# FoX attention: TensorE multiplies constants into an unused bank during two waits

## The chip, the cores and the metric

The kernel runs on one core of one Trainium2 chip, as one launch. The metric is the device time of the launch in microseconds; lower is better.

## The reference

One decoder block over 1024 tokens and 16 meta tokens of width 1024, in float32:

```python
h = _rmsnorm(hres, norm1_gain[l])
proj = jnp.matmul(h, w_in[l])
fq, fk, fv, flog, sq, sk, sv, ga, gb = jnp.split(proj, cuts, axis=-1)
...
o_a = _fox_attention(_pad_front(fq), _pad_front(fk), _pad_front(fv), _pad_front(log_f))
o_b = _swa_attention(_pad_front(sq), _pad_front(sk), _pad_front(sv), swa_sinks[l], slopes)
mix = jax.nn.sigmoid(ga) * jnp.matmul(o_a, w_fox_out[l]) + jax.nn.sigmoid(gb) * jnp.matmul(o_b, w_swa_out[l])
hres = hres + jnp.matmul(mix, w_out[l])
h2 = _rmsnorm(hres, norm2_gain[l]).reshape(B * L, D_MODEL)
hres = hres + _moe(h2, ...).reshape(B, L, D_MODEL)
```

`_fox_attention` is the part around the change: 8 heads of width 64, causal, blocks of 128 queries; the scores are `q k / 8 + F_i - F_j` with F the running sum of the log forget gates, then a softmax over the keys and the product with v. The mixture of experts (`_moe`) sends each token to 4 of 32 experts.

## The kernel before

The kernel is a chain of blocks (`nc.Block()`); in each of them every engine has its own program, and no engine goes on to the next block before all have left the last. The order is: norm and projections (to about 494 us), attention (FoX, then sliding window), output projections and router (from about 827 us), experts (from about 1070 us to the end). The large products split each f32 operand into two fp32r parts and make three passes (`three_passes`, L276 to L278); products in attention are plain f32 matmuls, and the profile shows each of those as two instructions with a weight load each.

The attention block works on 64 FoX units, `att`: 8 heads of 8 query tiles each, in the order 7, 0, 6, 1, 5, 2, 4, 3. Unit u needs, on TensorE: `scores(u)` (L1062; qT as weights, 66 rows, against up to 1040 key columns, into `score_buf[u % 2]`: banks 0 to 2, or banks 3 and 4), `turn(u, j)` (L1070; transposes of the probabilities against the identity into bank 5 or 6) and `value_products(j)` (L1085; 128x64 weights of V, into one half of bank 7). On VectorE: `softmax_front(u)` (L941 to L947: mask, row maximum, its negative) and `normalise(u)` (L956, L959). On ScalarE: `exponential(u)` (L858) and the copies of the turned probabilities (L907); ScalarE and VectorE also split the weights of the next block by rows (`split_hi_row`, L227, first at unit 3).

TensorE's program is in the order in which it is written: `scores(0)`, `scores(1)`, and then for each u `scores(u + 2)`, the turns of u and the value products of u - 1. Three waits set the pace at the start. `scores(0)` waits for head 0's kT and qT (`s_kq`), which SyncE loads first in this block, once the last stores of the block before have landed. `scores(u)` for u >= 2 waits until `exponential(u - 2)` has read the same buffer (`s_exp`). The turns of u wait for `normalise(u)` (`s_norm`). Behind kT and qT, SyncE's queue has the masks (`dist`), V, head 1's kT and qT and four weight transfers (`load_sub`, L201).

`cst` holds, from the first block on, the identity, an upper triangle of ones and a square of ones, 128 columns each; `ident` is its first part. Bank 5 is first written in this block by the first turn, at u = 0.

Of the kernel before, what the change touches and what calls it, by code (L numbers as in the profile page):

```python
# [22 lines left out]
P = 128  # L23
# [66 lines left out]
def block_kernel(nc, x, meta_tokens, norm1_gain, w_in, b_forget, fox_q_gain, fox_k_gain, swa_q_gain,  # L90
# [32 lines left out]
    with ctx:  # L123
        def sb(stack, name, shape, dt=f32):
            return stack.enter_context(nc.sbuf_tensor(name, shape, dt))
# [6 lines left out]
        def bank(b):  # L132
            return psum[:, b, :]
# [5 lines left out]
        cst = sb(ctx, "cst", list(CONST_SHAPES[0]))  # L139
        ident, tri_incl, ones = (cst[:, i * P:(i + 1) * P] for i in range(3))  # L140
# [27 lines left out]
        def chunk_subs(w, rows, cols):  # L168

            first = len(subs)  # L170
            for r0 in range(0, rows, HK * P):
                subs.append([(w[r0:r0 + HK * P, c:c + n].rearrange("(k p) n -> p k n", p=P), at, n)
                             for c, n, at in cols])
            return first, len(subs) - first, sum(n for _, n, _ in cols)
# [28 lines left out]
        def sub_width(n):  # L203
            return sum(w for _, _, w in subs[n])
# [53 lines left out]
        def slot(m):  # L258
            return (N0 + m) % RING
# [10 lines left out]
        def expert_lo(dve, m):  # L270
            dve.wait_ge(m_hi, m + 1)
            dve.tensor_tensor(wlo[slot(m)][:, :, :], raw[slot(m)][:, :, :],
                              whi[slot(m)][:, :, :].bitcast(f32), ALU.subtract).then_inc(m_lo, 1)

        def three_passes(pe, dst, x_hi, x_lo, w_hi, w_lo, first, last):
            pe.matmul(dst, x_hi, w_hi, start=first, stop=False)  # L276
            pe.matmul(dst, x_hi, w_lo, start=False, stop=False)  # L277
            return pe.matmul(dst, x_lo, w_hi, start=False, stop=last)  # L278
# [443 lines left out]
        def key_blocks(h, i):  # L722

            return [(b * P, P, b) for b in range(i + 1)] + [(META_AT, NM, META)]
# [10 lines left out]
        for _, blocks in att_jobs:  # L735
            pv_count.append(pv_count[-1] + min(2, len(blocks)))
# [38 lines left out]
        with ExitStack() as st:  # L775
# [46 lines left out]
            with nc.Block() as block:  # L822
# [220 lines left out]
                def _(pe):  # L1043
                    def scores(u):
                        h, i = att[u]
                        if i == ORDER[0]:
                            pe.wait_ge(s_kq[h % 2], 16 * 2 * (h // 2 + 1))
                        if u >= 2:
                            pe.wait_ge(s_exp, u - 1)
                        S = score_buf[u % 2]  # L1050
                        rows, keys = slice(0, AUG), kT[h % 2]
                        q = qT[h % 2][rows, i * P:(i + 1) * P]
                        runs = []
                        at = 0
                        for c, n, _ in key_blocks(h, i):
                            if runs and runs[-1][0] + runs[-1][2] == c and at % NC and n == P:
                                runs[-1][2] += n
                            else:
                                runs.append([c, at, n])
                            at += n  # L1060
                        for c, at, n in runs:
                            ins = pe.matmul(S[:, at:at + n], q, keys[rows, c:c + n], start=True, stop=True)  # L1062
                        ins.then_inc(s_S, 1)

                    def turn(u, j):
                        if j >= 2:
                            job_done(pe, j - 2)
                        blocks = att_jobs[j][1]
                        for m, (b, (c, n, tile)) in enumerate(blocks):
                            ins = pe.transpose(bank(5 + j % 2)[0:n, m * P:(m + 1) * P],  # L1070
                                               probs[u % 2][:, b * P:b * P + n], ident)
                        ins.then_inc(s_pt, 1)

                    def value_products(j):
                        u, blocks = att_jobs[j]
                        h, i = att[u]
                        if u % GROUP == 0 and u and j == jobs_of[u][0]:
                            pe.wait_ge(s_O, u // GROUP)
                        if j == 0:
                            pe.wait_ge(s_kv, 16 * 2)  # L1080
                        job_done(pe, j)
                        n_keys = len(key_blocks(h, i))
                        at = (groups[0] if i in groups[0] else groups[1]).index(i)
                        for m, (b, (c, n, tile)) in enumerate(blocks):
                            ins = pe.matmul(bank(7)[ODD if b % 2 else EVEN, at * P:(at + 1) * P],  # L1085
                                            V[0:n, tile, h * HD:(h + 1) * HD], probsT[j % PT_RING][0:n, m, :],
                                            start=(b < 2), stop=(b >= n_keys - 2))
                            if m >= len(blocks) - 2:
                                ins.then_inc(s_pv, 1)

                    def wide_score(w):
                        p, t = wide[w]
                        if t == 0:
                            pe.wait_ge(s_kq[p % 2], 16 * (FH + p // 2 + 1))
                        if w == 0:
                            pe.wait_ge(s_vm, 16 * 4)
                        if w >= 2:
                            pe.wait_ge(w_exp, 4 * (w - 1))
                        else:
                            pe.wait_ge(s_exp, N_UNITS - 1 + w)  # L1100
                        for i in range(t, t + 2):
                            for a in range(2):
                                rows = slice(HD * a, HD * a + HD)
                                ins = pe.matmul(wide_scores[w % 2][:, a, i - t, :], qT[p % 2][rows, i * P:(i + 1) * P],
                                                skT[rows, 2 * p // (SH // KVH), i * P:i * P + SPAN], start=True, stop=True)
                        ins.then_inc(w_S, 1)
# [13 lines left out]
                    def wide_products(w):  # L1120
# [7 lines left out]
                        for k in range(4):  # L1128
                            tile = t + k // 2 - 1 + k % 2
                            for a in range(2):  # L1130
# [4 lines left out]
                                if k == 3:  # L1135
                                    ins.then_inc(w_pv, 1)

                    scores(0)
                    scores(1)
                    for u in range(N_UNITS):  # L1140
                        if u + 2 < N_UNITS:
                            scores(u + 2)
                        else:
                            wide_score(u + 2 - N_UNITS)
                        pe.wait_ge(s_norm, u + 1)
                        for j in jobs_of[u]:
                            turn(u, j)
                        for j in jobs_of[u - 1] if u else []:
                            value_products(j)
# [463 lines left out]
        with ExitStack() as st:  # L1613
# [68 lines left out]
            with nc.Block() as block:  # L1682
# [165 lines left out]
                def _(dve):  # L1848
# [70 lines left out]
                    dve.sem_inc(m_glu, 1)  # L1919
                    dve.sem_inc(m_act, 1)  # L1920
                    expert_lo(dve, 0)
                    dve.wait_ge(m_const, 16)
                    one_hot(0, 0, 1)
                    expert_lo(dve, 1)
                    dve.wait_ge(m_perm, 1)
                    take_rows()
# [18 lines left out]
                    for m in range(2, LEAD):  # L1945
                        expert_lo(dve, m)
# [286 lines left out]
```

## Time and profile before

| | us |
|---|---|
| three runs | 2557.24, 2560.54, 2579.55 |
| median | 2560.54 |
| the profiled execution, its time | 2576.74 |
| the profiled execution, its span | 2575.0 |
| mean granted TensorE clock in it (share of full speed) | 0.959 |

In the profile, PE is TensorE's matmuls, PEld its weight loads, DVE is VectorE, ACT ScalarE, POOL GpSimd, SP SyncE; SPq is SyncE issuing a transfer. PEclk is the clock that TensorE was granted, 1.00 being 2.4 GHz and 0.50 being 1.2 GHz. L12 is line 12 of the kernel. A timeline row gives start and length in us, the engine, the line, what was written from what, the shapes and the count of merged instructions, and in brackets the idle time of the engine before and what ended it. A windows row gives a stretch, its length, for each engine the busy time and the number of instructions, then PEclk, the busy share of the DMA engines and GB/s.

### The profile page before, as it was taken

The page shows a single profiled execution, that of the slowest core. Times are in us where ns is not written, and L with a number is a line of the kernel's source. Part 1 is how long each engine was busy: PE and PEld are TensorE (multiplying, and loading weights), DVE is VectorE, ACT ScalarE, POOL GpSimd, SP SyncE. Part 2 cuts the span into 40 slices and gives each one's busy share as a digit, 9 for nine tenths or more (in the row PEclk, how much of TensorE's full clock was granted, in tenths as well). Part 3 has the DMA queues.
Part 4 walks back from the last instruction along what each step waited for, and adds up shares of the span by engine and source line. Part 5 has one row for each costly group of instructions (what it writes and reads, how often), then busy time and mean ns, then how long its engine had stood idle before and what let it go on. Part 6 is the DMA issues. An engine that isn't in the chain of part 4 may idle for free.

```text
span 2575.0 us, 44401 instructions
## 1 busy us (share of the span) xinstructions
PE 2424.6 (94%) x15950; PEld 1871.3 (73%) x15951; DVE 1695.8 (66%) x2269; ACT 1278.7 (50%) x1589; POOL 284.4 (11%) x181
## 2 busy tenths in 40 slices
PE   4999999899987999699999999999999999999997
PEld 4878787666655788577777777777777777777775
DVE  5342400035678455779788786799979996778776
ACT  4232311135567033456566554567656665566555
POOL 1000000000000110011111111211111111211211
PEclk9899999858999999699999999999999999999998
DMA  6122221310001433478888877899879987788768
GB/s 206 47 76 87 63 89 45 124 68 19 26 25 67 151 117 112 140 283 310 277 297 298 284 278 250 280 383 353 303 270 389 351 293 271 265 314 296 268 229 282
DMA packets 236710, 533.36 MB, mean 207 GB/s; under 512 B 15259, under 2 KB 33979, under 8 KB 236507
## 3 DMA queue, kind: packets, MB, share of 16 engines
q1 hardware_dynamic: 195472, 455.83, 48.7%
q0 software_dynamic: 18352, 57.95, 8.8%
q10 hardware_dynamic: 22811, 18.58, 2.2%
q8 instruction: 47, 0.77, 0.1%
q14 instruction: 28, 0.23, 0.0%
HBM read 486.74 MB, written 45.57 MB: 207 GB/s over the span
## 4 chain that ended last, share of the span: by engine, by line
PE 35%; DVE 11%; issue 7%; ACT 2%; DMA 2%; DVEq 1%; ACTq 0%; POOL 0%; SPq 0%; POOLq 0%
PE psum L276 8%; PE psum L278 8%; PE psum L277 8%; PE psum L2092 5%; DVE wlo L1955 5%; DVE mlo L1955 2%; PE psum L2046 2%; DMA raw<-w_up_dram 2%; ACT mhi L1802 1%; PE psum L2069 1%; PE psum L2076 1%; DVE up_part L1970 1%; DVEq L1659 1%; DVE gate_part L1961 1%; DVE gate_part L1966 1%
## 5 line engine op out<-in xcount | busy, mean ns | idle before, releaser
L1955 DVE TENSOR_TENSOR wlo<-raw,whi 128x2048 fp32r<-128x2048 f32 x256 | 585.0, 2285 | 118.1 <-ACT whi L1802 116.1
L1802 ACT ACTIVATE whi<-raw 128x2048 fp32r<-128x2048 f32 x256 | 487.2, 1911 | 191.6 <-DMA raw<-w_up_dram 155.2
L1955 DVE TENSOR_TENSOR mlo<-mraw,mhi 128x2048 fp32r<-128x2048 f32 x128 | 292.5, 2285 | 63.5 <-ACT mhi L1802 63.5
L276 PE MATMUL psum<-whi,xT_hi 128*128 128x512 f32 x768 | 311.0, 405 | 0.0
L277 PE MATMUL psum<-wlo,xT_hi 128*128 128x512 f32 x768 | 305.0, 397 | 0.0
L278 PE MATMUL psum<-whi,xT_lo 128*128 128x512 f32 x768 | 304.8, 397 | 0.0
L1802 ACT ACTIVATE mhi<-mraw 128x2048 fp32r<-128x2048 f32 x128 | 241.5, 1913 | 22.9 <-DMA mraw<-w_down_dram 21.8
L276 PE MATMUL psum<-whi,hT_hi 128*128 128x512 f32 (+3 forms) x600 | 235.7, 393 | 1.2 <-PE psum L278 1.2
L277 PE MATMUL psum<-wlo,hT_hi 128*128 128x512 f32 (+3 forms) x600 | 233.4, 389 | 0.0
L278 PE MATMUL psum<-whi,hT_lo 128*128 128x512 f32 (+3 forms) x600 | 231.3, 386 | 0.0
L276 PEld LDWEIGHTS psum<-whi,xT_hi 128*128 128x128 f32 x768 | 145.3, 189 | 38.6 <-issue 8.3
L278 PEld LDWEIGHTS psum<-whi,xT_lo 128*128 128x128 f32 x768 | 145.2, 189 | 35.0
L277 PEld LDWEIGHTS psum<-wlo,xT_hi 128*128 128x128 f32 x768 | 145.3, 189 | 32.6
L1717 POOL DMA_INDIRECT tokens<-h_d,idx_next x33 | 69.9, 2117 | 603.2 <-DVE gate_next L1865 603.2
L216 DVE TENSOR_TENSOR wlo<-raw,whi 128x2048 fp32r<-128x2048 f32 (+1 forms) x22 | 47.5, 2194 | 133.8 <-ACT whi L211 133.4
L276 PEld LDWEIGHTS psum<-whi,hT_hi 128*128 128x128 f32 (+1 forms) x600 | 114.4, 191 | 27.6 <-issue 2.9
L278 PEld LDWEIGHTS psum<-whi,hT_lo 128*128 128x128 f32 (+1 forms) x600 | 114.0, 190 | 24.9
L277 PEld LDWEIGHTS psum<-wlo,hT_hi 128*128 128x128 f32 (+1 forms) x600 | 114.1, 190 | 23.0
L1727 POOL DMA_INDIRECT out_dram<-y,idx_cur x32 | 51.2, 1600 | 682.4 <-ACT tail_y L1839 388.8
L1062 PE MATMUL psum<-kT,qT 66*128 66x16 f32 (+4 forms) x320 | 109.6, 480 | 10.2 <-DMA qT<-fqT_d 7.9
L474 ACT ACTIVATE stage<-psum 128x512 f32<-128x512 f32 (+1 forms) x41 | 24.5, 597 | 181.4 <-PE psum L278 181.4
L1062 PEld LDWEIGHTS psum<-kT,qT 66*128 66x128 f32 x320 | 64.9, 231 | 62.1 <-issue 46.7
(283 smaller groups left out, 4690.9 us busy)
## 6 DMA issues: line engine op xcount, KB each, us to landing
raw<-w_up_dram SPq DMA_DIRECT2D x196, 1024.0 KB, 7.3
mraw<-w_up_dram SPq DMA_DIRECT2D x66, 1024.0 KB, 8.4
raw<-w_down_dram SPq DMA_DIRECT2D x64, 1024.0 KB, 7.5
mraw<-w_down_dram SPq DMA_DIRECT2D x64, 1024.0 KB, 6.7
raw<-w_in_dram SPq DMA_DIRECT2D x16, 1024.0 KB, 6.4
gate_d<-stage ACTq DMA_DIRECT2D x32, 256.0 KB
side<-gate_d POOLq DMA_DIRECT2D x32, 256.0 KB, 3.0
xin<-x_dram POOLq DMA_DIRECT2D x8, 512.0 KB, 4.5
```

The source lines that it names most:

```text
L216: dve.tensor_tensor(wlo[n % RING][:, :, 0:w], raw[n % RING][:, :, 0:w], whi[n % RING][:, :, 0:w].bitcast(f32), ALU.subtract).then_inc(s_lo, 1)
L276: pe.matmul(dst, x_hi, w_hi, start=first, stop=False)
L277: pe.matmul(dst, x_hi, w_lo, start=False, stop=False)
L278: return pe.matmul(dst, x_lo, w_hi, start=False, stop=last)
L1062: ins = pe.matmul(S[:, at:at + n], q, keys[rows, c:c + n], start=True, stop=True)
L1659: return eng.value_load(table[0:1, row, bass.ds(j, 1)], min_val=0, max_val=most)
L1717: pool.indirect_dma_start(out=tokens[:, :], out_offset=None, in_=h2_d, in_offset=bass.IndirectOffsetOnAxis(ap=idx_next[:, 0:1], axis=0)).t ...
L1727: pool.indirect_dma_start(out=out2, out_offset=bass.IndirectOffsetOnAxis(ap=idx_cur[:, 0:1], axis=0), in_=y[:, :], in_offset=None, compute ...
L1802: act.activation(mhi[m % MRING][:, :, :], mraw[m % MRING][:, :, :], ACT.Copy).then_inc(m_hi, 1)
L1955: dve.tensor_tensor(mlo[m % MRING][:, :, :], mraw[m % MRING][:, :, :], mhi[m % MRING][:, :, :].bitcast(f32), ALU.subtract).then_inc(m_lo, 1)
L2046: ins = pe.transpose(job_bank(q)[:, i, :], src[:, c:c + P], ident)
L2092: ins = pe.matmul(dst[g * TAIL:(g + 1) * TAIL, :], src[:, k0 + k, :], w[:, k, g * n:(g + 1) * n], start=False, stop=k0 + k == KT - 1)
```

## The change

A new function issues a number of f32 matmuls with the identity as weights and the three constant squares of `cst` as 384 moving columns. TensorE's program calls it twice: 6 matmuls ahead of `scores(0)` and 4 behind `scores(1)`, all into bank 5. They wait for no semaphore and signal none, and nothing reads what they write; the first turn overwrites it. No other engine's program changes.

```diff
+        def keep_clock(pe, dst, times):
+
+            for _ in range(times):
+                pe.matmul(dst[:, 0:3 * P], ident, cst[:, 0:3 * P], start=True, stop=True)
...
+                    keep_clock(pe, bank(5), 6)
                     scores(0)
                     scores(1)
+                    keep_clock(pe, bank(5), 4)
                     for u in range(N_UNITS):
                         if u + 2 < N_UNITS:
                             scores(u + 2)
```

## Rows read from the trace of the kernel before

**Rows 1.** The page: span, engines in busy time, and the 40 slices.
```profile
span 2575.0 us, 44401 instructions
...
PE   4999999899987999699999999999999999999997
...
PEclk9899999858999999699999999999999999999998
```

**Rows 2.** Windows of the FoX stage: engines busy, granted clock (PEclk), DMA share, GB/s.
```profile
494.30:498.10 3.80, 0.00 (x0) 0.00 (x0) 0.40 (x2) 1.88 (x2) 0.00 (x0) 1.00 0.21 73
498.20:502.10 3.90, 0.00 (x0) 0.00 (x0) 0.00 (x0) 0.00 (x0) 0.00 (x0) 0.50 0.90 262
502.20:509.40 7.20, 4.87 (x10) 2.70 (x10) 2.38 (x7) 1.27 (x3) 0.00 (x0) 0.50 0.97 380
509.40:519.06 9.66, 9.66 (x40) 6.52 (x40) 4.51 (x12) 3.63 (x10) 0.00 (x0) 0.50 1.04 341
519.06:563.77 44.71, 44.71 (x173) 28.26 (x172) 16.75 (x44) 16.28 (x37) 0.00 (x0) 0.50 0.18 62
563.77:602.30 38.53, 38.53 (x139) 24.11 (x138) 15.33 (x40) 10.89 (x25) 0.00 (x0) 0.50 0.06 15
...
606.89:632.14 25.25, 24.34 (x173) 16.03 (x172) 16.05 (x44) 16.06 (x39) 0.00 (x0) 1.00 0.08 23
...
707.90:733.20 25.30, 24.39 (x174) 16.06 (x173) 16.11 (x44) 16.11 (x39) 0.00 (x0) 1.00 0.07 22
```

**Rows 3.** Timeline of all engines, 494 to 511 us: start, length, instruction, idle before.
```profile
495.89 0.17 DVE L1020 MEMSET V_pad<- 128x128 f32 x1 [84.05 <-PEq L383]
...
500.07 0.40 SPq L201 DMA_DIRECT2D raw<-w_fox_out_dram  x1
...
502.20 4.88 PE L1062 MATMUL psum<-kT,qT 66*128 66x512 f32 x10 [7.90 <-DMA qT<-fqT_d]
...
504.07 0.34 PEld L1062 LDWEIGHTS psum<-kT,qT 66*128 66x128 f32 x1 [0.52 <-issue]
504.92 0.34 PEld L1062 LDWEIGHTS psum<-kT,qT 66*128 66x128 f32 x1 [0.52 <-issue]
...
506.33 0.30 DVE L941 TENSOR_TENSOR psum<-psum,dist 128x128 f32<-128x128 f32 x1 [10.04 <-PE psum L1062]
...
509.40 3.35 PE L1062 MATMUL psum<-kT,qT 66*128 66x512 f32 x4 [2.33 <-ACT probs L858]
```

**Rows 4.** Timeline of PE alone, 600 to 604 us.
```profile
600.32 2.17 PE L1070 MATMUL psum<-cst,probs 128*128 128x128 f32 x9
602.41 1.69 PE L1085 MATMUL psum<-probsT,V 128*64 128x128 f32 x10
```

**Rows 5.** Windows around 110 us: PE busy, PEclk, DMA share, GB/s.
```profile
102.30:113.90 11.60, 11.60 (x54) 0.50 0.00 0
114.00:119.20 5.20, 5.20 (x14) 0.50 0.23 38
119.30:122.00 2.70, 2.70 (x13) 1.00 1.05 404
```

**Rows 6.** Timeline of PE around 110, 1298 and 1488 us.
```profile
110.30 3.15 PE L681 MATMUL psum<-z,cst 128*128 128x8 f32 x14
...
115.83 0.63 PE L277 MATMUL psum<-wlo,hT_hi 128*128 128x512 f32 x1
...
1298.27 0.73 PE L2069 MATMUL psum<-biases,pick 128*128 128x512 f32 x2 [2.45 <-DVE hidT_lo L1851]
...
1488.42 1.22 PE L2069 MATMUL psum<-biases,pick 128*128 128x512 f32 x2 [2.47 <-DVE hidT_lo L1851]
```

**Rows 7.** Timeline of ScalarE: its first split of a weight row.
```profile
528.21 0.62 ACT L227 ACTIVATE whi<-raw 128x512 fp32r<-128x512 f32 x1
```

**Rows 8.** Transfers issued from 490 to 530 us: size, median us to landing.
```profile
V<-v_d SPq DMA_DIRECT2D x1, 2560.0 KB, 10.8
raw<-w_fox_out_dram SPq DMA_DIRECT2D x2, 1024.0 KB, 17.5
```

## The prediction

> **What bounds the kernel now.** I read the page first. TensorE is busy in nearly every slice, so the kernel is as long as TensorE takes; the one thing in it that does not fit is the row of the granted clock, which shows 5 and 8 in the ninth and tenth slices, while TensorE's busy row shows 9 in both [rows 1]. A slice is 64.4 us, so for about 100 us TensorE worked without a break at a lower clock. The windows of that stretch, the FoX attention stage, say where. TensorE stops at 494.3 us; the granted clock is still 1.00 (2.4 GHz) until 498.1 us and 0.50 (1.2 GHz) from 498.2 us on. It stays at 0.50 through the first scores, the whole of head 0 and nearly the whole of head 1, until after 602.3 us, and is 1.00 in the six later heads [rows 2]. What ends the work there is TensorE alone: in the head from 519.06 to 563.77 us it is busy for all 44.71 us, with VectorE at 16.75 and ScalarE at 16.28 us; in a head at the high clock it is busy for 24.34 of 25.25 us, with VectorE at 16.05 us [rows 2]. One head at 1.2 GHz therefore costs 44.71 - 25.26 = 19.45 us more than one at 2.4 GHz.
>
> Then the timeline of all engines, for the two idle stretches. Nothing of the new block runs before VectorE's memset at 495.89 us. TensorE waits from there for the first kT and qT until 502.20 us. It does scores(0) and scores(1) and is idle again for 2.33 us, until ScalarE's first exponential lets scores(2) start at 509.40 us [rows 3].
>
> **The change part by part.** The filler is a 128-row, 128-column weight with 384 moving columns of f32. An f32 matmul shows as two instructions. At the low clock a 512-column instruction starts every 0.85 us (weight loads at 504.07 and 504.92 us) [rows 3], so 384 columns take 2 x 0.85 x 384/512 = 1.28 us at 1.2 GHz and half of it, 0.64 us, at 2.4 GHz.
>
> First filler, 6 matmuls: they can start at about 495.9 us. The clock is then still high, and they run 3.84 us, to about 499.7 us. The keys land at 502.2 us, so the filler costs nothing; even if its last third ran at the low clock it would end by about 501.5 us. Its cover is the wait for kT and qT. It touches no DMA queue, so the landing does not move. It leaves TensorE idle from 499.7 to 502.2 us, 2.5 us. Does the clock survive such a gap? The trace has both answers: after an idle stretch of 2.45 us two 512-column instructions take 0.73 us at 1298.27 us, and after one of 2.47 us the same two take 1.22 us at 1488.42 us, at the low clock [rows 6]. So the first filler alone is a toss.
>
> Second filler, 4 matmuls after scores(1). At the high clock scores(0) takes 1040 columns at 4 passes, 1.73 us, instead of 3.47 us, so VectorE starts 1.7 us earlier, near 504.6 us. From VectorE's start to scores(2) the trace has 509.40 - 506.33 = 3.07 us [rows 3], which is VectorE and ScalarE work and does not change: scores(2) could start near 507.6 us. scores(1) ends near 504.3 us and the filler, 2.56 us, near 506.9 us: hidden, with 0.7 us to spare. If the clock has fallen by then, the filler takes 5.12 us against the 2.33 us it has, and scores(2) starts at most 507.07 + 5.12 = 512.2 us, 2.8 us later than before.
>
> What does such a filler do to a low clock? In this kernel the low clock ends after stretches in which TensorE streams through the whole array. From 102.3 to 113.9 us it is busy without a break at 0.50, with matmuls of 8 columns; then 128x128 weights with 512 columns follow back to back, at 0.50 from 114.0 to 119.2 us, and from 119.3 us it is 1.00 [rows 5, 6]. In the FoX stage the scores use 66 rows and the value products 64 columns of the array. The clock came back at about 604 us, right behind the one unbroken run of nine full-array transposes with ten value products [rows 4]. The second filler at the low clock is 5.12 us of full-array streaming, as long as the longest such stretch that I found it to need (5.2 us), with the scores ahead of it and behind it. I therefore take it that the clock is high by the end of the second filler whether or not the first has held it.
>
> Here a rule bears on the case: the Trainium skill, TensorE: Matmul & The Clock Gate, Part 1, says that the throttled clock is the default and that activity releases it. By that alone head 0 would have released it soon after 509 us without any filler, and the change would bring only the 2 us or so of the first scores. The trace disagrees: 93 us of busy TensorE at 0.50 did not release it [rows 2].
>
> **The sum**, against the profiled execution (span 2575.0 us, its time 2576.74 us). From scores(2) to the same point two heads on (606.89 us) the kernel before takes 606.89 - 509.40 = 97.49 us. At the high clock this is the first 9.66 us x 25.26/44.71 = 5.5 us and two heads of 25.26 us, together 56.0 us: 41.5 us less. The start adds a gain of up to 1.8 us (clock never fell) or a loss of up to 2.8 us (clock low to the end of the second filler). So the change takes off 38.7 to 43.3 us; I take 42, nearer the upper end, as a loss of the full 2.8 us needs the clock low from the first score on. Is something late next? V is issued ahead of the first weight rows (500.07 us) and takes 10.8 us [rows 3, 8], so it is there by 510.9 us; the first value products come at about 511 us or later. ScalarE needs the first weight rows at its fourth unit, at 528.21 us before [rows 7]; by the same scaling that is 513.1 + 9.15 x 0.565 = 518 us, and transfers issued from 500.07 us take a median of 17.5 us [rows 3, 8], so they land near 517.6 us: level, at worst some tenths. Later stages wait for the attention stage's end, and their transfers for buffers that this kernel's own progress frees, so the whole gain is passed on.
>
> The runs shown: 2557.24, 2560.54 and 2579.55, and 2576.74 us when profiled. The two pairs are 19.3 us apart, which is one head's 19.45 us. I read it so that in two of these four the low clock lasted one head less; this is an estimate. The profiled time less 42 us is 2534.7 us; the upper pair's mean, 2578.1, gives 2536.1; the lower pair's, 2558.9, less 42 - 19.45 = 22.6, gives 2536.3; the median, 2560.54, gives 2538.0. **I forecast 2536 us**, 1.0% under the median.
>
> **The rivals.**
> *The fillers bring the clock back a head late.* Against it is the 5.2 us comparison above; for it, that constants (mostly zeros) may count for less than data, and that no row shows such a filler. Then it returns after the transposes and products of head 0, one head earlier than profiled: 2576.7 - 19.5 = 2557 us, plus 0 to 2.8 us. About 2558.
> *The fillers do not move the clock.* The low stretch stays as it was in each run: 2560.5 us and up to 2.8 us of the second filler, 2562.
> *Slower:* the second filler runs at the low clock and holds scores(2) back by its full 2.8 us, and this shift moves the dense run of transposes and products at 600.32 to 604.0 us [rows 4] past the moment at which the chip would have raised the clock; the low stretch then lasts a head longer. It costs 19.45 + 2.8 = 22.3 us, 2583 us from the median. It decides only if the filler itself raises nothing.
> *The gain is eaten later:* some later stage waits for memory whatever TensorE does, and the time stays at 2560. Every load behind the attention is released by a buffer that the kernel itself frees, none by time, so I see no such wait.
>
> **How the numbers follow.** Clock high from the second filler on: 0.86, with a range of its own of 2531 to 2541.5 (38.7 to 43.3 us, and the 3 us by which the runs of a pair differ). A head late: 0.06. No effect: 0.03. Slower rival: 0.03. Eaten later: 0.02. The range that holds 8 in 10 is 2530 to 2545 us. About 1% (25.6 us) is what a measurement of this kernel can tell from no change; that line lies at 2534.9 us, inside the likeliest case, just under its middle. Of its 0.86 I put 0.41 below the line and 0.45 above; the other cases are within 1% of before. With some allowance for runs before that come out at the upper pair: faster 0.43, same 0.54, slower 0.03.
>
> **What would show it.** The granted clock should be 1.00 from 510 us at the latest to the end of the FoX stage; heads 0 and 1 should take 25.3 us each; the first filler should be over before TensorE's first score, which should still start at 502.2 us; scores(2) should start between 507.6 and 512.2 us. I am wrong if the clock is 0.50 behind the second filler, if heads 0 and 1 at 1.00 take over 26 us, or if a stage behind the attention grows by more than 3 us.

## The result, and the profile after

| | before | after |
|---|---|---|
| median of five runs | 2560.68 | 2536.54 |
| lowest, highest | 2557.24, 2579.55 | 2534.89, 2538.15 |
| profiled execution, its time | 2576.74 | 2535.39 |
| its span | 2575.0 | 2533.6 |

The ratio of the means, after to before, is 0.9886, with a 95% interval of 0.9849 to 0.9923: faster by 1.1%. The medians are 24.1 us or 0.94% apart. The forecast was 2536 us. The five runs of the changed kernel lie within 3.3 us, those of the kernel before within 22.

From the page after, the span, TensorE's busy row and the clock row, which answer to [rows 1]:

```profile
span 2533.6 us, 44441 instructions
...
PE   4999999999978998799999999999999999999997
...
PEclk9899999999999998799999999999999999999998
```

The 8, 5 and 8 of the eighth to tenth slices have become 9, 9 and 9. The lowest digits that are left, 8 and 7, are those of the sixteenth and seventeenth slices, the router and the start of the experts. A 9 can still hide a few microseconds of low clock, as the end of this section shows.

Windows of the kernel after, with the columns of [rows 2] (busy time of PE, PEld, DVE, ACT and POOL, then granted clock, DMA share, GB/s):

```profile
495.81:499.92 4.11, 4.11 (x12) 2.17 (x12) 0.41 (x2) 1.24 (x1) 0.00 (x0) 1.00 0.53 153
499.93:502.01 2.08, 0.00 (x0) 0.00 (x0) 0.00 (x0) 0.00 (x0) 0.00 (x0) 1.00 1.03 311
502.02:507.30 5.28, 5.24 (x18) 2.87 (x18) 2.37 (x7) 1.26 (x3) 0.00 (x0) 1.00 1.02 426
507.31:513.09 5.78, 5.41 (x40) 3.72 (x40) 4.49 (x12) 3.42 (x10) 0.00 (x0) 1.00 0.97 243
513.09:538.34 25.25, 24.34 (x173) 16.05 (x172) 15.69 (x43) 15.89 (x37) 0.00 (x0) 1.00 0.58 208
538.34:563.60 25.26, 24.34 (x173) 16.05 (x172) 18.30 (x49) 14.04 (x34) 0.00 (x0) 1.00 0.09 23
563.60:588.86 25.26, 24.35 (x174) 16.06 (x173) 16.07 (x44) 16.08 (x39) 0.00 (x0) 1.00 0.08 23
...
785.20:788.40 3.20, 3.20 (x8) 2.43 (x8) 2.66 (x5) 3.20 (x7) 0.00 (x0) 0.50 1.05 405
```

And TensorE's timeline at the start of the block, which answers to [rows 3]:

```profile
495.81 4.11 PE L278 MATMUL psum<-cst 128*128 128x384 f32 x12 [1.54 <-PEq L388]
502.02 2.56 PE L1067 MATMUL psum<-kT,qT 66*128 66x512 f32 x10 [2.11 <-DMA qT<-fqT_d]
504.43 2.83 PE L278 MATMUL psum<-cst 128*128 128x384 f32 x8
507.31 1.90 PE L1067 MATMUL psum<-kT,qT 66*128 66x512 f32 x6
```

The first filler (twelve instructions, L278) starts at 495.81 us and is over by 499.92 us; the keys land at 502.0 us, nearly when they did before (502.20 us); the second filler starts behind scores(1) and ends just as scores(2) may start, at 507.31 us. In this execution the clock is 1.00 from the first filler to the end of the FoX attention, and heads 0 and 1 take 25.25 and 25.26 us, where they took 44.71 and 43.12 us [rows 2].

Where the time went, from these rows and [rows 2, 3]: scores(2) starts 509.40 - 507.31 = 2.1 us earlier; the stretch behind it takes 5.78 instead of 9.66 us (3.9 us); head 0 is 19.5 us shorter; and the next one 43.12 - 25.26 = 17.9 us. Together 43.3 us at the point that was 606.89 us before and is 563.60 us now. The span is 41.4 us shorter, so about 2 us are lost again behind the FoX attention. The same columns, over the output projections and the router's products, and from there to the first expert product, show where. First the kernel before:

```profile
827.00:1037.80 210.80, 206.75 (x1003) 168.74 (x1003) 116.67 (x262) 60.87 (x107) 24.70 (x47) 1.00 0.41 136
1037.80:1076.13 38.33, 15.99 (x85) 14.00 (x85) 30.60 (x109) 16.05 (x19) 2.00 (x2) 0.54 0.40 138
```

Then the kernel after:

```profile
783.79:996.14 212.35, 208.30 (x1003) 170.16 (x1003) 117.01 (x262) 60.86 (x107) 24.70 (x47) 0.99 0.40 135
996.14:1034.88 38.74, 17.56 (x84) 15.68 (x85) 30.63 (x109) 16.04 (x19) 2.00 (x2) 0.51 0.40 137
```

The output projections still start 43.2 us earlier. Their stretch is then 1.55 us longer with the same work, and in it the clock is 0.50 from 785.1 to 788.4 us, where the kernel before runs at 1.00: 3.3 us at half pace cost about 1.6 us. Another 0.4 us are lost between the router and the experts, where the clock falls 0.5 us behind the start of the second stretch after the change and 3.1 us behind it before. So the first expert product starts 41.2 us earlier (1034.88 us, before 1076.13 us). Why the clock falls at 785.1 us is open; TensorE had just waited 2.24 us, as it does in the kernel before without a fall. Each profile of this study has two to four such short low stretches between the end of the FoX stage and the first output products, not always at the same places.

### The profile page after: what moved, and what is told of

It is laid out like the page before. It is cut to its first block, busy times and chain, and to the rows that moved or that the text cites. A ratio compares the mean times of both kernels' runs of the same rounds, so it can differ in the third digit from the quotient of the medians.

```text
span 2533.6 us, 44441 instructions
## 1 busy us (share of the span) xinstructions
PE 2389.7 (94%) x15970; PEld 1853.4 (73%) x15971; DVE 1696.4 (67%) x2269; ACT 1278.0 (50%) x1589; POOL 286.0 (11%) x181
## 4 chain that ended last, share of the span: by engine, by line
PE 36%; DVE 11%; issue 7%; ACT 2%; DMA 2%; DVEq 1%; ACTq 0%; POOL 0%; SPq 0%; POOLq 0%
PE psum L281 9%; PE psum L283 8%; PE psum L282 8%; PE psum L2099 6%; DVE wlo L1962 4%; DVE mlo L1962 2%; PE psum L2053 2%; DMA raw<-w_up_dram 2%; ACT mhi L1809 1%; PE psum L2076 1%; PE psum L2083 1%; DVE up_part L1977 1%; DVE gate_part L1968 1%; DVE gate_part L1973 1%; DVEq L1666 1%
## 5 line engine op out<-in xcount | busy, mean ns | idle before, releaser
L281 PE MATMUL psum<-whi,T_hi 128*128 128x512 f32 x256 | 103.9, 406 | 3.1 <-DVE T_lo L1427 2.2
L1284 POOL DMA_DIRECT2D side<-gate_d x32 | 17.2, 538 | 793.9 <-POOLq L827 719.2
```

## The experiments

Ten further kernels ran, and the changed kernel again. Two questions needed them. The profile of the changed kernel shows a clock that never fell in the FoX stage, so it doesn't tell whether the second filler, on which the forecast hung, does anything. And the forecast leaned on a reading of what raises a low clock, the streaming of the whole array, that one profile could not carry. For all medians below: the kernel before ran beside them 91 times in three sets of runs, with medians of 2559.7, 2556.9 and 2558.1 us. Its executions scatter over more than 60 us, so I compare medians and whole lists. The first set has the first filler only, the second filler only, a quarter of the columns and the transposes; the second has a quarter of the rows, the padded scores, twice the filler and the experts' prologue; the third has the rest. Differences of 1 to 3 us between sets are not firm.

**The change alone and again.** No edit.

> The changed kernel itself, once more, beside the two others of this call and with more executions of the kernel before. The theory says that the change takes a lottery away: the kernel before should again scatter from about 2535 to 2600 us in steps of some 19 us (one head at the low clock), the changed one should stay between 2533 and 2541 us. Rival (the first measurement was a lucky draw of the changed kernel too): it shows executions above 2550 us.

Measured: median 2535.7 us, 2530.3 to 2541.9 us in 12 executions, a little wider than expected and none near 2550; the kernel before, in the same set, 28 executions from 2537.2 to 2602.6 us. Its 91 executions of all sets fall into groups: 21 below 2550 us (mean 2540.5), 42 from 2553 to 2563 us (2557.8), 13 from 2570 to 2585 us (2575.9) and 15 from 2590 us on (2597.1). The steps between the means are 17.3, 18.1 and 21.2 us: one head at the low clock costs 19.45 us by [rows 2]. I read it so that before the change each execution drew how many heads it spent at 1.2 GHz. The profiled ones agree: the clock was low for 106 us in the kernel before at 2576.7 us, and for 157 us, 51 us more where a head is 44.7 us, at 2597.6 us with the first filler only. The mean over all 91 is 2562.9 us; the changed kernel's over 17 is 2536.0 us, 1.05% less. The profile of this run shows what the first one did not, the clock falling and coming back. A row of its timeline, then windows of TensorE alone (busy, clock, DMA share, GB/s):

```profile
504.08 4.52 PE L278 MATMUL psum<-cst 128*128 128x384 f32 x8
...
493.00:504.60 11.60, 7.77 (x28) 0.99 0.65 227
504.80:508.00 3.20, 3.20 (x6) 0.53 0.93 382
508.50:515.00 6.50, 6.14 (x42) 1.00 1.03 303
```

The second filler ran from 504.08 us to about 508.5 us here. The clock fell at 504.4 us, behind the wait for the keys and the first scores, and was back at 507.9 us, inside the filler. So the forecast's mechanism, back by the end of the second filler, is seen at work inside the changed kernel, and the first filler does not always hold the clock.

**First filler only.**

```diff
-                    keep_clock(pe, bank(5), 4)
```

> Only the 6 matmuls ahead of scores(0); the 4 behind scores(1) are gone. Theory (the second filler is what counts, since it streams through the whole array between two runs of scores that use 66 rows): the first filler leaves the clock high up to about the keys' landing, it falls in the idle 2.7 us behind scores(1) or just before, and heads 0 and 1 run at 44.7 us as before: 2555 to 2580 us, with an execution now and then near 2536. Rival (the first filler alone keeps the clock from falling, the second only decorates): clock at 1.00 through head 0, 2536 to 2538 us.

Measured: median 2577.6 us; 11 executions: 2539.1, 2540.3, 2555.6, 2557.1, 2557.1, 2577.6, 2581.4, 2581.5, 2586.9, 2597.6 and 2599.9 us. That is the scatter of the kernel before. TensorE's timeline in its profiled execution:

```profile
497.98 2.56 PE L1067 MATMUL psum<-kT,qT 66*128 66x512 f32 x10 [2.45 <-DMA qT<-fqT_d]
503.28 3.59 PE L1067 MATMUL psum<-kT,qT 66*128 66x512 f32 x6 [2.74 <-ACT probs L863]
```

Windows of TensorE alone in the same execution (busy, clock, DMA share, GB/s):

```profile
495.00:500.60 5.60, 3.09 (x12) 1.00 1.00 359
500.80:657.00 156.20, 153.72 (x592) 0.50 0.17 56
658.00:665.00 7.00, 7.00 (x45) 1.00 0.18 49
```

The clock is still high through the wait for the keys (to 497.98 us) and the first scores, and falls at about 500.7 us, 0.2 us after TensorE has gone into the 2.74 us wait for the softmax. So it is not that wait that the fall follows, but what lies ahead of it: the 2.45 us wait for the keys and 2.56 us of scores with 66 rows. Which of the two counts, no run separates. Then it is low for 157 us, and TensorE is busy for 153.7 of the 156.2 us in the second row. Keeping the clock up to the first scores alone changes nothing that these runs can see; the rival falls. That a second filler is what counts, the next run shows.

**Second filler only.**

```diff
-                    keep_clock(pe, bank(5), 6)
```

> Only the 4 matmuls behind scores(1). Theory: the clock falls near 498 us as before, scores(0) and scores(1) run at the low clock, the filler takes 5.1 us there and raises the clock by about 510 us; scores(2) starts 1 to 2.8 us later than the 509.4 us of before, heads 0 and 1 take 25.3 us each: 2537 to 2541 us. Rival (the clock was only held, and a filler cannot raise it): 2560 to 2583 us, with the clock at 0.50 until some run of transposes and value products in head 0 or 1.

Measured: median 2538.7 us, 2537.9 to 2541.5 us in 10 executions, the narrowest list of the study. TensorE's timeline:

```profile
501.38 4.87 PE L1067 MATMUL psum<-kT,qT 66*128 66x512 f32 x10 [8.55 <-DMA qT<-fqT_d]
506.09 5.47 PE L278 MATMUL psum<-cst 128*128 128x384 f32 x8
511.35 0.85 PE L1067 MATMUL psum<-kT,qT 66*128 66x512 f32 x1
```

Windows of TensorE alone in the same execution (busy, clock, DMA share, GB/s):

```profile
494.90:511.80 16.90, 10.42 (x19) 0.50 0.89 281
512.00:517.00 5.00, 4.63 (x38) 1.00 1.05 387
```

The clock is low from 494.9 us, as before. The filler takes 5.3 us at 1.2 GHz from its start to scores(2), which starts 511.35 - 501.38 = 9.97 us behind scores(0) instead of 7.20 us [rows 3], 2.8 us late as worked out. The clock rises at 511.9 us, some 0.4 us behind the filler's end. These 4 matmuls carry the change. The changed kernel is 2 to 3 us ahead (2536.5 and 2535.7 against 2538.7 us), in other sets of runs; this fits what the first 6 can save, the 2.8 us of the late start.

**Half the second filler, no first.**

```diff
-                    keep_clock(pe, bank(5), 6)
...
-                    keep_clock(pe, bank(5), 4)
+                    keep_clock(pe, bank(5), 2)
```

> No first filler, and only 2 matmuls behind scores(1). At the low clock they take 2.6 us against a cover of 2.3 us. Theory (it takes a stretch of full rows to raise the clock, and half the stretch raises it only in part of the executions): a mixture of executions near 2538 us and executions one, two or three heads higher, near 2557, 2577 and 2597 us. Rival (any full-row work behind the first scores is enough): 2536 to 2541 us throughout, as with 4.

Measured: median 2551.5 us; 2534.8, 2535.8, 2536.2, 2538.8, 2545.2, 2557.9, 2559.2, 2561.4, 2597.6 and 2597.9 us. A mixture, as the theory had it: five of ten executions lie below 2550 us. The kernel before has 21 of 91 there with no filler at all, so ten executions don't settle how often two matmuls help. In the profiled one (2535.8 us) the clock rose from 0.50 to 1.00 at 508.9 us, at the end of the two. Four matmuls never missed in 10 executions alone and 17 in the changed kernel.

**Twice the second filler.**

```diff
-                    keep_clock(pe, bank(5), 4)
+                    keep_clock(pe, bank(5), 8)
```

> The second filler with 8 matmuls instead of 4. At the high clock it takes 5.1 us from about 504.6 us and ends near 509.8 us, 2.5 us past the point where scores(2) could start (507.3 us in the changed kernel): the cover is gone and the whole kernel is 2.4 to 2.6 us longer than the changed one, about 2539 us. Rival (the stage has slack behind scores(2), as the softmax of unit 1 is waiting): 2536 to 2537 us.

Measured: median 2539.9 us, 2534.9 to 2543.6 us. That is 3.4 and 4.2 us over the changed kernel's medians, against 2.4 to 2.6 expected, between sets of runs. TensorE's timeline:

```profile
501.02 3.79 PE L1067 MATMUL psum<-kT,qT 66*128 66x512 f32 x10 [2.62 <-DMA qT<-fqT_d]
504.65 7.55 PE L278 MATMUL psum<-cst 128*128 128x384 f32 x16
512.04 1.80 PE L1067 MATMUL psum<-kT,qT 66*128 66x512 f32 x6
```

In this execution the clock had fallen at 502.2 us and came back at 509.0 us, inside the filler, so the filler took 7.4 us and scores(2) started 11.0 us behind scores(0), where it is 5.3 us in the changed kernel. The cover is as thin as the forecast said: what a filler takes past it is paid, and there is more of it when the clock is low.

**A quarter of the columns.**

```diff
-                pe.matmul(dst[:, 0:3 * P], ident, cst[:, 0:3 * P], start=True, stop=True)
+                pe.matmul(dst[0:32, 0:3 * P], ident[:, 0:32], cst[:, 0:3 * P], start=True, stop=True)
```

> Both fillers with as many matmuls and moving columns, but weights of 32 columns instead of 128, so TensorE is occupied for as long and a quarter of the array works. Theory (the clock follows how much of the array works): as before, clock low from about 498 us through head 0 at least, 2555 to 2582 us. Rival (the clock follows whether TensorE is busy at all): as the changed kernel, 2534 to 2538 us.

Measured: median 2537.3 us, 2532.8 to 2539.9 us. TensorE's timeline:

```profile
494.88 4.03 PE L278 MATMUL psum<-cst 128*32 128x384 f32 x12 [1.54 <-PEq L388]
501.18 2.56 PE L1067 MATMUL psum<-kT,qT 66*128 66x512 f32 x10 [2.27 <-DMA qT<-fqT_d]
503.67 2.77 PE L278 MATMUL psum<-cst 128*32 128x384 f32 x8
506.47 1.90 PE L1067 MATMUL psum<-kT,qT 66*128 66x512 f32 x6
```

All at the high clock, and the whole kernel as fast as with full weights. The profiled execution shows the clock held and not raised; that it was also raised where it fell is only inferred from the ten times, none of which is above 2540 us. My theory, that the share of the whole array counts, falls; the new one was that rows count and columns do not.

**A quarter of the rows.**

```diff
-                pe.matmul(dst[:, 0:3 * P], ident, cst[:, 0:3 * P], start=True, stop=True)
+                pe.matmul(dst[:, 0:3 * P], ident[0:32, :], cst[0:32, 0:3 * P], start=True, stop=True)
```

> Both fillers with full 128-column weights and as many moving columns, but 32 rows of weights and of moving data instead of 128. After the quarter of the columns did as well as the whole, the new theory is that the clock follows TensorE's occupation weighed by the rows in use (the scores use 66 of 128, the value products and transposes nearly all), not by the columns. Theory: fillers of 32 rows do little: the clock falls and stays low for most of head 0 at least, 2555 to 2598 us. Rival (any occupied time counts alike): 2532 to 2540 us as with 32 columns.

Measured: median 2547.7 us; 2542.4, 2544.5, 2544.9, 2546.7, 2546.9, 2548.5, 2564.4, 2579.9, 2583.1 and 2597.1 us. TensorE's timeline:

```profile
492.84 5.40 PE L278 MATMUL psum<-cst 32*128 32x384 f32 x12 [1.54 <-PEq L388]
499.24 4.88 PE L1067 MATMUL psum<-kT,qT 66*128 66x512 f32 x10 [1.00 <-DMA qT<-fqT_d]
504.04 5.48 PE L278 MATMUL psum<-cst 32*128 32x384 f32 x8
509.46 3.60 PE L1067 MATMUL psum<-kT,qT 66*128 66x512 f32 x6
```

Windows of TensorE alone in the same execution (busy, clock, DMA share, GB/s):

```profile
495.60:529.50 33.90, 32.90 (x101) 0.50 0.78 275
529.70:535.00 5.30, 5.30 (x36) 1.00 0.01 2
```

TensorE is as occupied as with the other fillers (only 1.0 us idle before the keys), and yet the clock falls during the first filler, at 495.5 us, and the second one does not raise it: it comes back at 529.6 us, in head 0. In no profile did the clock fall while a first filler with all rows ran. So equal occupation with fewer rows does not do the same; this rival falls. But six of ten executions lie at 2542 to 2549 us, not above 2555 as I had expected: the low stretch there is shorter than the kernel before's usual one. Why is open; the fillers also delay scores(2) by about 3 us (10.2 us behind scores(0)) and so move all of head 0.

**All rows in the scores, no filler.**

```diff
+                    for i in range(2):
+                        dve.memset(kT[i][HD:P, :], 0.0).then_inc(s_zero, 1)
+                        dve.memset(qT[i][HD:P, :], 0.0).then_inc(s_zero, 1)
...
-                        rows, keys = slice(0, AUG), kT[h % 2]
+                        rows, keys = slice(0, P), kT[h % 2]
...
-                    keep_clock(pe, bank(5), 6)
...
-                    keep_clock(pe, bank(5), 4)
```

> No filler at all. Instead the scores use 128 rows: rows 66 to 127 of kT and qT are zero (four memsets on VectorE at the start of the block, for which SyncE's first loads wait), so they take the same time and give the same sums. Theory (rows in use count): the clock still falls in the wait for the keys near 498 us, but comes back within some us of the first scores, at the latest early in head 0; heads 0 and 1 take 25.3 us: 2537 to 2543 us, the memsets costing under 1.5 us of the start. Rival (what keeps the clock low is the small instructions and the hand-overs between them, not the rows): 2555 to 2598 us as before.

Measured: median 2539.3 us, 2538.5 to 2542.9 us in 10 executions. TensorE's timeline:

```profile
500.79 4.88 PE L1073 MATMUL psum<-kT,qT 128*128 128x512 f32 x10 [8.71 <-DMA qT<-fqT_d]
508.00 3.60 PE L1073 MATMUL psum<-kT,qT 128*128 128x512 f32 x6 [2.33 <-ACT probs L866]
```

Windows of TensorE alone in the same execution (busy, clock, DMA share, GB/s):

```profile
496.30:513.20 16.90, 10.08 (x24) 0.50 0.95 310
513.40:518.00 4.60, 4.52 (x36) 1.00 1.05 387
```

The scores take as long with 128 rows as with 66 (the first ten instructions 4.88 us in both, [rows 3]), and scores(2) starts 7.21 us behind scores(0), as before. The clock is low from 496.3 us and back by 513.4 us, with no filler. This is the cause of the long low stretch, shown from the other side: not the wait alone, which only starts it, but that the FoX work, with 66 rows in its scores, mostly did not bring the clock back although TensorE was busy all the time. It is no strict rule: 21 of the 91 executions of the kernel before lie below 2550 us, with 66 rows and no filler. The memsets are not quite free. Ahead of head 0's loads SyncE waits 1.0 us for them (engine and line, what it waited for, us in total, times, longest):

```profile
SPq L839 <- DVE qT L1030: 1.0, 1, 1.0
```

The first load is issued 2.1 us behind VectorE's first memset of the block, where it was 1.25 us before (495.89 to 497.14 us), so they cost about 0.8 us.

**Transposes as filler.**

```diff
-                pe.matmul(dst[:, 0:3 * P], ident, cst[:, 0:3 * P], start=True, stop=True)
+                for k in range(6):
+                    pe.transpose(dst[:, (k % 3) * P:(k % 3 + 1) * P], ones, ident)
```

> Each filler matmul is replaced by 6 transposes of 128x128 constants, about the same time. In the kernel before, the low clock ended right behind nine transposes with ten value products, so by the trace transposes count like other full-array work: as the changed kernel, 2534 to 2541 us. The Trainium skill, TensorE: Matmul & The Clock Gate, Part 4, says that a transpose does not count as busy in the same way; by that rule the fillers would do nothing: 2557 to 2582 us.

Measured: median 2537.0 us, 2529.8 to 2539.6 us. In the profiled execution the clock fell at 502.4 us and came back at 509.2 us, during the second filler of 24 transposes (from 504.91 us to about 509.7 us). Windows of TensorE alone (busy, clock, DMA share, GB/s):

```profile
499.00:502.30 3.30, 1.02 (x3) 1.00 1.03 358
502.40:509.10 6.70, 6.70 (x29) 0.50 0.98 364
509.30:515.00 5.70, 5.33 (x43) 1.00 1.04 340
```

Transposes raise the clock here; the rule that the expectation takes from the Trainium skill does not hold for these.

**The same in the experts' prologue.**

```diff
+                    keep_clock(pe, bank(0), 5)
                     pe.wait_ge(m_tri, 16)
...
+                    keep_clock(pe, bank(0), 2)
                     n = n_items(pe)
```

> The changed kernel with two more fillers of the same kind, into bank 0, in the prologue of the experts' block: 5 matmuls in the 6.7 us wait for the item table, 2 in the 2.2 us wait for the gathered tokens. In the changed kernel the clock is low there from 996.7 to 1041.1 us, and TensorE's transposes and first expert products from 1031.6 to 1041 us run at half pace. Theory: the clock is high from about 1028 us, the transposes (2.0 us) and the first 12 products (5.2 us) halve, and the experts' block is 2 to 4 us shorter: 2533 to 2535 us. Rival (VectorE's splits, 6.9 of 7.0 us busy in this stretch, are the bound): 2536 us, no change.

Measured: median 2535.1 us, 2531.4 to 2538.0 us: at most 1.4 us under the changed kernel, with lists that overlap. TensorE's timeline:

```profile
1023.85 6.53 PE L278 MATMUL psum<-cst 128*128 128x384 f32 x10
...
1033.79 1.09 PE L2053 MATMUL psum<-cst,tokens 128*128 128x128 f32 x8 [1.07 <-DVEq L1947]
...
1037.04 0.79 PE L2076 MATMUL psum<-biases,pick 128*128 128x512 f32 x1 [1.94 <-DVE xT_lo L1858]
```

The fillers do raise the clock (at 1030.0 us), and the transposes of the tokens take 1.09 instead of 1.96 us. But TensorE then waits 1.94 us for VectorE's xT_lo, where it waited 0.91 us, and the clock falls once more from 1036.8 to 1040.2 us, so six of the first twelve products still run at half pace, where all twelve did. The rival, that VectorE is the bound, fits the longer wait; the times alone can't tell it from the theory.

**Everything together.** The changed kernel with the zero rows and the experts' fillers.

> The changed kernel with both further steps: zero rows that make the scores use 128 rows, and the fillers in the experts' prologue. Theory: the zero rows save the 0 to 2.8 us that a clock fallen at the start still costs, the experts' fillers about 1.5 us: 2533 to 2535 us at the median, 1 to 3 us under the changed kernel. Rival: with the fillers in place the rows change nothing, 2535 us as with the experts' fillers alone.

Measured: median 2534.7 us, 2531.6 to 2538.4 us, against 2535.7 us for the changed kernel in the same set. One microsecond with overlapping lists is not a difference that these runs can tell; no version clearly beats the changed kernel.

## Why the prediction was right, and where it was not

*What ends the work in the stage.* Right. One head costs 25.26 us at the high clock and 44.71 at the low one, and the two early heads took exactly what the later ones take.

*The first filler.* Costs nothing, as said; it took 4.1 us rather than 3.84, and the gap behind it was 2.1 rather than 2.5 us. "Alone a toss" was right in its result: without the second filler the kernel scatters as before. The profile puts the fall behind the first scores rather than in the gap for the keys. Inside the changed kernel, too, the first filler held the clock in one profiled execution and not in the other.

*The second filler.* The term on which the forecast stood, and it held: the clock was raised within the filler with the first one there, and 0.4 us behind its end without it, with scores(2) 2.8 us late as the bound said. With both fillers scores(2) started at 507.31 us, forecast 507.6.

*Why it raises the clock.* This step was wrong in one half. I argued from "full-array streaming", and put the 64 columns of the value products beside the 66 rows of the scores as reasons for the low stretch. The columns play no part that these runs can see: 32 of them do as well as 128. Fillers with 32 rows did not do it, and scores with 128 rows did. The forecast did not suffer, as the filler has all of both; that part is luck. One reading was wrong as well. The prediction calls the nine transposes and ten value products at 600.32 us "the one unbroken run" behind which the clock came back. The kernel before has the same run in head 0:

```profile
555.60 2.17 PE L1070 MATMUL psum<-cst,probs 128*128 128x128 f32 x9
557.69 1.73 PE L1085 MATMUL psum<-probsT,V 128*64 128x128 f32 x10
```

The clock stayed at 0.50 there [rows 2]. The run comes once per head and raises the clock in one and not in another, which fits groups of times a head apart; what decides it is open.

*The sum.* 42 us was taken; 43.3 us came at the end of the FoX stage, the upper end of the range, and 41.4 us of the span were left. The step "the whole gain is passed on" was off by 2 us: most of it is a new low stretch of 3.3 us at the start of the output projections, a cost that the sum had at nothing. So 1.3 us too little at the FoX stage and 1.9 us left out behind it nearly cancel; that the 42 us came out so close is luck in part.

*The reading of the runs shown.* Two pairs a head apart was an estimate from four numbers; 91 executions show four such groups. What I had not concluded from it is that there are executions with almost no low stretch and with three heads of it: 21 of the 91 had 4.5 us to gain (2540.5 against 2536.0), and 15 had 61. The forecast for the median was right because the median lies in the second group. It was close by a reading of four times, which is thin ground.

*The rivals.* "A head late" and "do not move the clock" did not occur in any of the changed kernel's executions. The slower rival needed a filler that raises nothing; the runs with half a filler and with 32 rows show what it would have looked like, single executions near 2597 us.

## What to carry to other kernels

Where a profile shows TensorE fully busy at 1.2 GHz, look for what started it (a wait) and, separately, for what keeps it there: here matmuls with half of the rows empty. A few microseconds of matmuls with all rows, placed right ahead of the work that matters and inside a wait, or zero rows that fill up the contraction for the price of a few memsets, took the low stretch away here; a filler that ends before the last wait did not. Run the kernel before many times: a lottery over heads shows as groups of times at equal steps, and a median of three hides it.

## What was not expected of the hardware

Weights of 32 columns keep the clock as well as 128 (2537.3 against 2536.5 us), while 32 rows with all columns do not (2547.7 us, up to 2597). Ten instructions of scores take 4.88 us with 66 rows and with 128. Filler transposes raised the clock as matmuls did (2537.0 us). The longest low stretch seen, 157 us, began 0.2 us into a wait of 2.7 us, behind 2.56 us of scores and a wait of 2.45 us.
